# A hybrid decoder layer: u, z_pool and z_attn projected as three blocks of 1024 columns, with the attention of a head moved among the next head's chunks

## What was changed

The 24 chunks of u, z_pool and z_attn become three blocks of 1024 columns in the form of the value blocks. The six blocks follow the query and key chunks of heads 0, 1, 2, 3, 5 and 6. A block of u or z comes out with tokens in partitions; TensorE turns it by sixteen 128 x 128 transposes after the fourth chunk of the following head, and ScalarE takes it from PSUM (a copy for u, a tanh for z). VectorE gates all of z_pool at once in head 4, all of z_attn in head 7 (heads 0 to 6 of y), and does the trailing means two to a head in heads 3 to 6. Scores, turns and mix of a head come in the middle of the next head's first chunk, after its second and after its third; those of the last head come amid the first pairs of the first gate block. That gate block has one S pair where it had two.

```diff
-V_HEADS = (0, 2, 5)
-VALUE_BLOCKS = len(V_HEADS)
-PATTERNS = ('CCSCSCSC', 'CCSCSCSC', 'CCSCSCSC', 'CCCSCSCC', 'CCSCSCSC', 'CCSCSCSC', 'CCSCSCSC')
-GATES = len(PATTERNS) - VALUE_BLOCKS
+VALUES, U_POOL, Z_POOL, Z_ATTN = range(4)
+BLOCK_HEADS = (0, 1, 2, 3, 5, 6)
+BLOCK_KINDS = (VALUES, U_POOL, VALUES, Z_POOL, VALUES, Z_ATTN)
+HEAD_BLOCKS = len(BLOCK_HEADS)
+PATTERNS = ('CCSCSCSC', 'CCSCSCSC', 'CCSCSCSC', 'CCSCSCSC', 'CCSCSCSC', 'CCSCSCSC', 'CCCCCSCC', 'CCSCSCSC', 'CCSCSCSC', 'CCSCSCSC')
+GATES = len(PATTERNS) - HEAD_BLOCKS
 PAIRS = KT // 2
 PROJ_CHUNKS = 2
 QK, V_GROUP, V_TILES = 2 * GROUPS, 4, 10
-A_BANKED = QK + 3
-def has_values(h):
-    return h in V_HEADS
-def value_block(h):
-    return V_HEADS.index(h)
+A_BANKED = QK
+SCORES_AT, TURNS_AT, MIX_AT, Z_TURNS_AT = 0, 1, 2, 3
...
-POOL_AT = 2
+LAST_SCORES, LAST_TURNS, LAST_MIX = 0, 2, 3
+POOLS_AT, FIRST_POOLS = (3, 4), 3
...
+        def block_rows(w, n):
+            if w == HEAD_BLOCKS - 1:
+                return (z_first, z_second)[n][:, :, :]
+            return (vt if BLOCK_KINDS[w] == VALUES else z_rows)[:, n, :, :]
+        def mixed_bank(h):
+            return mixed_ps[:, :] if h < A_STEPS - 1 else attn_ps[:, 3 * 512:4 * 512]
...
-            def value_products(h):
-                w = value_block(h)
+            def head_block(h):
+                w = block_of(h)
                 pairs = pairs_of(w)
                 made = [pair for seven, pair in pairs if seven]
                 pe.wait_ge(pt_split, FROM + h * PT_BANKS)
+                if w > 0 and BLOCK_KINDS[w - 1] != VALUES:
+                    turned_read(w - 1)
...
+            def turn_rows(w):
+                pe.wait_ge(values_summed, 2 * (w + 1))
+                pe.wait_ge(pt_split, FROM + (BLOCK_HEADS[w] + 1) * PT_BANKS)
+                for m in range(4):
+                    for f in range(2):
+                        for t in range(TT):
+                            cols = slice((m % 2 * 2 + f) * P, (m % 2 * 2 + f + 1) * P)
+                            done = turn(turned_rows(m)[:, f * SEQ + t * P:f * SEQ + (t + 1) * P],
+                                        block_rows(w, m // 2)[:, t, cols], ident[:, :])
+                    done.then_inc(z_turned, 1)
+            def turned_read(w):
+                pe.wait_ge({U_POOL: u_ready, Z_POOL: szp_ready, Z_ATTN: y_gated}[BLOCK_KINDS[w]], 4)
             def head(i, first):
-                for j in range(a_chunks(i)):
+                for j in range(QK):
                     n = START[i] + j
                     if first and j < ABREAST:
                         if j == 0:
                             first_chunks()
                         continue
-                    if QK <= j < u_pool_at(i):
-                        if j == QK:
-                            value_products(i)
-                        continue
                     if first and j in APART:
                         chunk(n, lambda k: (apart(ABREAST), xt[:, k, :, :], k == 0, k == KT - 1))
                     else:
                         chunk(n, from_x(bank_of(n, 0)),
-                              (lambda: scores(i)) if j == u_pool_at(i) else None)
+                              (lambda: scores(i - 1)) if i > 0 and j == SCORES_AT else None)
                     next_bank(n)
-                    if j == turns_at(i):
-                        turn_probs(i)
-                    if j == turns_at(i) + 1 and i < A_STEPS - 1:
-                        mix(i)
-            for i in range(A_STEPS - 1):
+                    if i > 0 and j == TURNS_AT:
+                        turn_probs(i - 1)
+                    if i > 0 and j == MIX_AT:
+                        mix(i - 1)
+                    if i > 0 and j == Z_TURNS_AT and has_block(i - 1) and BLOCK_KINDS[block_of(i - 1)] != VALUES:
+                        turn_rows(block_of(i - 1))
+                if has_block(i):
+                    head_block(i)
+            for i in range(A_STEPS):
                 head(i, i == 0)
-            head(A_STEPS - 1, False)
             pool_map()
-            mix(A_STEPS - 1)
             def gate_block(g):
...
+                        if g == 0 and p == LAST_SCORES:
+                            scores(A_STEPS - 1)
+                        if g == 0 and p == LAST_TURNS:
+                            turn_probs(A_STEPS - 1)
+                        if g == 0 and p == LAST_MIX:
+                            mix(A_STEPS - 1)
...
+            def turned_out(w):
+                for m in range(4):
+                    act.wait_ge(z_turned, 4 * (w // 2) + (m + 1 if BLOCK_KINDS[w] == U_POOL else 4))
+                    if BLOCK_KINDS[w] == U_POOL:
+                        activation(p_f[:, 2 * m:2 * m + 2, :].rearrange("p a s -> p (a s)"), turned_rows(m),
+                                   ACT.Copy).then_inc(u_ready, 1)
+                    else:
+                        activation(turned_tanh(w, m), turned_rows(m), ACT.Tanh, scale=0.5).then_inc(tanh_done, 1)
...
             def pool(h):
+                dve.wait_ge(u_ready, h // 2 + 1)
+                chain.link(copy(in_halves(u_pad[:, PAD:PAD + SEQ]), p_f[:, h, :].rearrange("p (a n) -> p a n", a=TT)))
...
+            def gate_pool(w):
+                dve.wait_ge(tanh_done, 4)
+                both = szp[:, :, :].rearrange("p a s -> p (a s)")
+                chain.link(ts(both, both, 0.5, 0.5, ALU.mult, ALU.add))
+                for tile in range(POOL_TILES):
+                    done = stt(out=szp[:, tile, :], in0=attn_ps[:, tile * SEQ:(tile + 1) * SEQ],
+                               scalar=pool_scale[:, tile:tile + 1], in1=szp[:, tile, :], op0=ALU.mult, op1=ALU.mult)
+                    if tile % 2 == 1:
+                        done.then_inc(szp_ready, 1)
+            def gate_y(w):
+                for n, rows in enumerate((z_first, z_second)):
+                    dve.wait_ge(tanh_done, 4 + 2 * n + 2)
+                    both = rows[:, :, :].rearrange("p t c -> p (t c)")
+                    chain.link(ts(both, both, 0.5, 0.5, ALU.mult, ALU.add))
+                    chain.link(tt(both, attn_ps[:, n * 1024:(n + 1) * 1024], both, ALU.mult))
+                    count = min(4, A_STEPS - 1 - 4 * n)
+                    at = y_f[:, 4 * n:4 * n + count, :].rearrange("p a s -> p (a s)")
+                    tt(at, at, both[:, 0:count * SEQ], ALU.mult).then_inc(y_gated, 2)
             def head(i, first):
-                z_attn, u_pool, z_pool = z_attn_at(i), u_pool_at(i), z_pool_at(i)
                 for j in range(a_chunks(i)):
                     n = START[i] + j
-                    if j == z_pool:
-                        normalise(i)
-                    if j == turns_at(i) + 1:
-                        pt_lo_parts(i)
-                    if j == z_pool and i == A_STEPS - 1:
-                        freed(n - 1)
-                        pool(i)
-                    if j == u_pool and has_values(i):
-                        add_value_sums(value_block(i))
+                    behind = block_of(i - 1) if i > 0 and has_block(i - 1) else None
+                    if i > 0 and j == TURNS_AT:
+                        normalise(i - 1)
+                    if i > 0 and j == MIX_AT:
+                        pt_lo_parts(i - 1)
+                    if i > 0 and j == MIX_AT + 1:
+                        mixed_out(i - 1)
+                    if behind is not None and j == 0:
+                        add_value_sums(behind)
                     for item in items_of(n):
-                        if has_values(i) and item == sevens_end(value_block(i)):
-                            add_value_sevens(value_block(i))
+                        if has_block(i) and item == sevens_end(block_of(i)):
+                            add_value_sevens(block_of(i))
                         if not first or j > 0:
                             lo_parts(item + AHEAD)
                     if first and j == COMBOS_AT:
@@ -1320,10 +1385,16 @@
                         make_combos()
                     if first and j == COMBOS_AT + 3:
                         combo_lo_parts()
-                    if i > 0 and j == POOL_AT:
-                        pool(i - 1)
-                    if i == A_STEPS - 1 and j == POOL_AT + 2:
+                    if behind is not None and j == 0 and BLOCK_KINDS[behind] == VALUES:
+                        v_lo_parts(behind)
+                    if i > 0 and j == SCORES_AT:
+                        masked_max(i - 1)
+                    if i == A_STEPS - 1 and j == MIX_AT + 1:
                         p_lo_parts()
+                    if behind is not None and j == Z_TURNS_AT + 1 and BLOCK_KINDS[behind] == Z_POOL:
+                        gate_pool(behind)
+                    if behind is not None and j == Z_TURNS_AT + 1 and BLOCK_KINDS[behind] == Z_ATTN:
+                        gate_y(behind)
                     if j < QK:
                         g = j // 2
```

(197 more changed lines are left out.)

74 lines of the change are left out of this document (42 added, 32 removed).

## The program it belongs to

```python
h = x @ w_in                        # 2048 -> 16384 columns
q, k, v, z_attn, u_pool, z_pool, g_pre = split(h)   # 3072, 3072, 3072, 1024, 1024, 1024, 4096
# 8 head slots of 128 columns, three groups (window, dilation): (128,1), (512,4), (2048,16)
o = sum over groups of w_g * softmax(q_g k_g^T / sqrt(128), masked) v_g    # w_g from the denominators
y_attn = o * silu(z_attn)
p = trailing mean of u_pool (windows 2, 4, 8, 16 by channel group) - u_pool
y_pool = (p @ w_pool) * pool_scale * silu(z_pool)
g_attn, g_pool = split(sigmoid(g_pre + b_gate))
merged = g_attn * (y_attn @ w_proj_attn) + g_pool * (y_pool @ w_proj_pool)
return layer_norm(2 ** 0.25 * x + merged @ w_out) * ln_gamma + ln_beta
```

## Where the time went without the edit

| | before |
|---|---|
| time, median of 3 | 927.46 us |
| profiled execution | 926.75 us, span 924.9 us |
| TensorE (PE) busy | 917.9 us, 99% |
| VectorE (DVE) busy | 720.8 us, 78% |
| ScalarE (ACT) busy | 441.6 us, 48% |
| granted TensorE clock | 0.999 |
| chain of waits, by engine | PE 98%, DVE 1% |
| DMA | 180.79 MB, 195 GB/s over the span |

### Profiler output for the unedited kernel

How to read it: one execution, slowest core, us unless ns; L and a number is a source line. 1 busy time by engine, 2 the same in 40 slices (tenths; PEclk the granted TensorE clock), 3 DMA queues, 4 the chain that set the end, 5 groups by cost and what they waited for, 6 DMA issues and landing times.

```text
span 924.9 us, 11792 instructions
## 1 busy us (share of the span) xinstructions
PE 917.9 (99%) x4778; PEld 784.2 (85%) x4778; DVE 720.8 (78%) x1053; ACT 441.6 (48%) x571; POOL 0.2 (0%) x4
## 2 busy tenths in 40 slices
PE   9999999999999999999999999999999999999997
PEld 7888888888888888888888889888888888888887
DVE  6998776778876776779877778998867898766866
ACT  6555534445644435346444445545534555433340
POOL 0000000000000000000000000000000000000000
PEclk9999999999999999999999999999999999999999
DMA  9756554546454554537554554465754646668432
GB/s 375 246 182 227 181 184 143 189 165 232 162 193 158 177 195 164 182 137 247 169 190 169 182 182 161 163 249 193 281 185 140 227 175 228 227 224 323 182 137 92
DMA packets 26858, 180.79 MB, mean 195 GB/s; under 512 B 3247, under 2 KB 3503, under 8 KB 6191
## 3 DMA queue, kind: packets, MB, share of 16 engines
q1 hardware_dynamic: 25776, 173.71, 52.3%
q10 hardware_dynamic: 1028, 6.33, 1.7%
HBM read 177.93 MB, written 2.10 MB: 195 GB/s over the span
## 4 chain that ended last, share of the span: by engine, by line
PE 98%; DVE 1%; DMA 0%; ACT 0%; DVEq 0%; issue 0%
PE proj_ps L526 27%; PE proj_ps L532 14%; PE attn_ps L518 9%; PE attn_ps L520 9%; PE attn_ps L519 9%; PE proj_ps L520 4%; PE proj_ps L519 4%; PE proj_ps L518 4%; PE mixed_ps L520 2%; PE mixed_ps L518 2%; PE mixed_ps L519 2%; PE value_ps L520 2%; PE value_ps L518 2%; PE value_ps L519 2%; PE mixed_ps L642 1%; PE proj_ps L567 1%
## 5 line engine op out<-in xcount | busy, mean ns | idle before, releaser
L1252 DVE TENSOR_TENSOR w_lo<-w_raw,w_hi 128x1024 fp32r<-128x1024 f32 (+1 forms) x354 | 405.4, 1189 | 60.5 <-ACT w_hi L911 60.0
L911 ACT ACTIVATE w_hi<-w_raw 128x1024 fp32r<-128x1024 f32 (+1 forms) x354 | 347.9, 1029 | 214.3 <-PE attn_ps L520 72.9
L526 PE MATMUL proj_ps<-xt,w_hi 128*128 128x512 f32 x1088 | 342.2, 396 | 0.0
L532 PEld LDWEIGHTS proj_ps<-xt,w_lo 128*128 128x128 f32 x1088 | 204.4, 188 | 48.2
L532 PE MATMUL proj_ps<-xt,w_lo 128*128 128x256 f32 x1088 | 213.9, 278 | 0.0
L526 PEld LDWEIGHTS proj_ps<-xt,w_hi 128*128 128x128 f32 x1088 | 165.9, 189 | 0.5
L918 ACT ACTIVATE corr<-proj_ps 128x256 f32<-128x256 f32 x70 | 26.8, 383 | 197.8 <-PE proj_ps L532 194.8
L518 PE MATMUL attn_ps<-w_hi,xt 128*128 128x512 f32 x235 | 91.4, 389 | 0.0
L519 PE MATMUL attn_ps<-w_lo,xt 128*128 128x512 f32 x235 | 91.4, 389 | 0.0
L520 PE MATMUL attn_ps<-w_hi,xt 128*128 128x512 f32 x235 | 91.4, 389 | 0.0
L1116 DVE TENSOR_TENSOR qk_f<-proj_ps,corr 128x256 f32<-128x256 f32 x46 | 19.5, 423 | 68.4 <-ACT corr L918 68.3
(11 more groups left out here) (287 smaller groups left out, 1226.0 us busy)
## 6 DMA issues: line engine op xcount, KB each, us to landing
w_raw<-in_weights SPq DMA_DIRECT2D x158, 1024.0 KB, 4.8
first_raw<-in_first SPq DMA_DIRECT2D x8, 640.0 KB, 7.8
bias_rows<-in_gate_bias ACTq DMA_DIRECT2D x4, 512.0 KB, 3.9
res<-in_x_rows ACTq DMA_DIRECT2D x1, 2048.0 KB
out_rows<-res SPq DMA_DIRECT2D x8, 256.0 KB, 2.1
gamma<-in_gamma_row ACTq DMA_DIRECT2D x1, 1024.0 KB
beta<-in_beta_row ACTq DMA_DIRECT2D x1, 1024.0 KB
mask<-in_mask SPq DMA_DIRECT2D x1, 512.0 KB, 18.0
```

Of the source, the lines that this page charges most:

```text
L526: mm(bank, w_hi[:, slot, k * P:(k + 1) * P], tile.rearrange("p a s -> p (a s)"), start=first, stop=False)
L532: done = mm(bank[:, SEQ:2 * SEQ], w_lo[:, slot, k * P:(k + 1) * P], tile[:, 0, :], start=False, stop=last)
L911: activation(w_hi[:, i % RING, cols], w_raw[:, n % RING, cols], ACT.Copy).then_inc(hi_split, 1)
L1252: tt(w_lo[:, i % RING, cols], w_raw[:, n % RING, cols], w_hi[:, i % RING, cols].bitcast(F32), ALU.subtract).then_inc(lo_split, 1)
```

## A guess before measuring

TensorE, busy 99% of the span, was taken as the bound where the change acts. Its sum, 3.7 us off, gave 923.8 us; about 5 us of wait for VectorE in head 4 made 928.8 us, range 923.5 to 931.5.

## On the chip

The edit hardly moved the run time (+0.32%).

The changed kernel takes 930.31 us (median of 10 runs, 929.03 to 931.1) against 927.16 us of the kernel before in the same comparison (median of 10 runs): a ratio of 1.0032, 95% interval 1.0022 to 1.0041. It is slower by 3.15 us, 0.3%.

What follows compares the result with a forecast made beforehand.

Steps and rivals of the forecast that it cites:

- The direction: Whole kernel: no measurable difference from the kernel before, or slightly slower, at 928.8 us.
- the wait: In the middle of head 5's first chunk, TensorE waits about 5 us for head 4's last keys, split late by VectorE.
- the gating of z_pool: VectorE in head 4: eight steps of 0.485 us and one pass of 2048, some 5.6 us.
- TensorE's own sum: TensorE's work over the kernel: 9.3 - 4.9 - 0.7 = 3.7 us off, giving 923.8 us.
- the blocks: On TensorE, 24 chunks of u and z become three blocks of 41.5 us each, taking 9.3 us off.
- 48 turns: Added on TensorE: three times sixteen turns of u and z, put at 4.9 us.
- the gate block: First gate block on TensorE: loses one of two pairs of seven, three matmuls more, 0.7 us.
- vector work of 21 us: VectorE in head 4: about 21 us from the end of chunk 3 until the last keys are split, in order.
- 16 us of TensorE: TensorE's turns and two chunks bring it to the middle of head 5's first chunk after about 16 us.
- the case that was given the highest chance: Whole kernel slower than the kernel before by over 0.2%, chance 0.36.
- The other side: Head 4's vector work fits or is hidden, wait below 1 us: 924.2 us; faster by over 0.2% had chance 0.29.
- work behind a block is hidden: In other heads with pools, a following block of 41.5 us hides the wait for VectorE's work.

## Looking back

### Why the prediction was right

- **The outcome.** A time of 928.8 us in a range of 923.5 to 931.5 us was forecast, no measurable difference or slightly slower; 930.31 us was measured, 3.15 us above the kernel before. The direction and the wait held; the point was 1.5 us low. Against the kernel before, which the forecast took at 927.46 us, 1.3 us more was forecast.
- **The main cause** of the slower kernel is one wait of TensorE in the middle of head 5's first chunk, for the last keys of head 4, which VectorE splits late because two pools and the gating of z_pool stand ahead of them, together with the slower clock right after it: 4.2 us and 2.5 us. With both pools moved out of head 4 and nothing else changed the kernel took 924.6 us instead of 930.31 us, 0.26% faster than the kernel before (0.16% to 0.36%). The gating was moved in no run; its part is read from the 4.4 us that it takes in VectorE's queue.
- **TensorE's own sum** was forecast as 9.3 us off for the blocks, 4.9 us on for 48 turns, 0.7 us on for the gate block: 3.7 us off. In the trace after, a block takes 41.5 us where eight chunks took 44.6 us, and the turns take 1.67 us a block, 5.0 us; with the 0.7 us, which follow from the count of matmuls, that is 3.6 us off. With the pools moved, 2.3 us of that remained (924.6 against 926.93 us): 1 us was lost again in two blocks that ran 0.5 us long behind three pools (42.0 against 41.5 us), and the last 0.3 us lie within the spread of the runs (1.0 us).
- **The wait** was forecast as about 5 us: vector work of 21 us in order from the end of chunk 3 of head 4 against 16 us of TensorE. The trace has 19.8 us (347.3 to 367.1 us) against 15.8 us, and 4.05 us of idle time, 4.2 us from start to start. The term that was too large is the gating of z_pool: 5.6 us by estimate, 4.4 us measured, with 1.22 us for the pass of 2048 and 0.40 us from start to start of its eight steps. These do not depend on each other; the steps of a pool do, and follow each other after 0.52 us. That this is the reason was not tried.
- **What the sum lacked** is the clock. TensorE's wait was taken at its own length only. After it the granted clock read 0.50, which is 1.2 GHz, for the scores and the next two steps of the chunk, and 2.5 us were lost. With the wait filled by 18 matmuls that add no result and take as long, the clock stayed at 1.00 and the kernel took 927.75 us, 2.56 us less (2.3 us if each is taken against the kernel before in its own comparison), with nothing else changed. The Trainium skill, page "TensorE: Matmul & The Clock Gate", section "Part 1: The HAM clock gate", says that the array's clock has an idle state of 1.2 GHz and a busy state of 2.4 GHz, and that it is in the lower one after being idle; this trace agrees, with 0.50 after the wait and 1.00 until TensorE stopped.
- **The sum as measured:** 9.3 us off, 5.0 + 0.7 us on, 4.2 us of wait, 2.5 us of slow clock: 3.1 us on; 3.15 us were measured (930.31 - 927.16).
- **What was luck.** The forecast's own terms, as measured, come to 0.6 us on, and without the slow clock alone the kernel was not measurably slower than before (927.75 us, ratio 1.0009, 0.9999 to 1.0018). That it came out clearly slower, the case that was given the highest chance by a little (0.36 against 0.35), rests on a term that the forecast did not have; that the point was still near is helped by the wait having been put 0.8 us too high.
- **The other side**, that the vector work would be hidden and the kernel take 924.2 us, did not come by the change itself; but it is where the kernel goes when the wait is mended: 924.6 us with both pools moved, 924.91 us with one.
- That work behind a block is hidden was right for two pools to a head: the blocks of heads 3, 5 and 6 took 41.5 us in the changed kernel, as the others did. For three it was not quite: such blocks took 42.0 us.

### What to carry to other kernels

When work moves off a saturated TensorE onto a VectorE that is 78% busy, look not at the mean but at the one stage where VectorE's queue, in its order, stands ahead of something that TensorE needs soon; put the movable part (here the pools) in a stage that is followed by a long stretch of TensorE work without such a need, and not too much of it: two pools cost nothing there, three cost 0.5 us. A wait of some microseconds in a stream of matmuls is to be priced with the clock that follows it: here 4.05 us of standing still cost about 6.7 us, 4.2 us of delay and 2.5 us of slow clock. If such a wait can't be avoided, matmuls without a use in its place take part of the price away (2.3 to 2.6 us here).

### What had not been expected of the hardware

- After 4.05 us without a matmul the granted clock fell from 1.00 to 0.50; work began again at 367.15 us, and the clock was back at 1.00 between 372.2 and 372.6 us. A wait of 0.64 us at the same place left it at 1.00. Between these two lengths nothing was tried.
- The clock began to fall while TensorE stood still: 1.00 in 363 to 365 us, 0.65 in 365 to 367 us, 0.50 in 367 to 371 us.
- The ten runs of the changed kernel lie between 929.03 and 931.1 us, a spread of 2.1 us, where the kernel before and the one with both pools moved spread over 0.8 and 1.0 us. Why is open. The length of the slow clock alone does not order them: the mean granted clock was 0.998 in the run of 929.07 us and in that of 931.1 us, as in kernels without the wait, and 0.994 to 0.996 in the other eight. The 2.5 us of slow clock are those of the traced run (930.43 us, 0.995).
- One pass over 128 x 2048 floats with two constants, in place in SBUF, took 1.22 us, less than the 2.35 us of two subtractions of 128 x 1024 with two tensors read.
